# A two-layer hybrid encoder on eight cores: who issues a batch of copies, the pace of LayerNorm chains, and who casts two tiles

**Profile.** How to read it: one execution, slowest core, us unless ns; L and a number is a source line. 1 busy time by engine, 2 the same in 40 slices (tenths; PEclk the granted TensorE clock), 3 DMA queues, 4 the chain that set the end, 5 groups by cost and what they waited for, 6 DMA issues and landing times.

```text
span 1473.7 us, 25459 instructions; the slowest of 8 cores (1466.9 to 1473.7 us)
## 1 busy us (share of the span) xinstructions
PE 1384.7 (94%) x9666; PEld 934.5 (63%) x9666; DVE 956.1 (65%) x1607; ACT 781.1 (53%) x1378; POOL 164.1 (11%) x284
## 2 busy tenths in 40 slices
PE   4999579999999999999899999999999999999996
PEld 2667346666666666666566666666666666666676
DVE  4555568687832587862378768758876237979656
ACT  1445565877720577850155345338786008676345
POOL 2000111111100111110001110111111001121100
PEclk9999899999999999999999999999999999999998
DMA  9464233744445344445424543534445454575423
GB/s 139 54 118 143 70 104 49 117 82 72 72 68 79 50 78 78 74 78 79 73 44 65 79 72 58 79 66 80 78 72 86 71 88 75 95 129 106 80 47 78
DMA packets 76964, 118.88 MB, mean 81 GB/s; under 512 B 5520, under 2 KB 40128, under 8 KB 76848
## 3 DMA queue, kind: packets, MB, share of 16 engines
q0 software_dynamic: 59696, 99.82, 42.7%
q1 hardware_dynamic: 17152, 17.44, 5.0%
HBM read 200.21 MB, written 8.39 MB: 142 GB/s over the span
## 4 chain that ended last, share of the span: by engine, by line
PE 72%; DVE 14%; ACT 5%; issue 4%; SPq 3%; DMA 2%; POOL 0%; DVEq 0%; ACTq 0%; POOLq 0%
PE ps L431 50%; PE ps L648 15%; DVE hr L1101 3%; SPq L1592 3%; PE ps L688 2%; DVE hr L1104 2%; DMA hb<-xT 2%; PE ps L554 1%; PE ps L494 1%; DVE arena L1325 1%; DVE cb L1336 1%; DVE cb L1398 1%; DVE arena L1391 1%; ACT cb L972 1%; DVE arena L1408 1%
## 5 line engine op out<-in xcount | busy, mean ns | idle before, releaser
L431 PE MATMUL ps<-hb,ringA 128*128 128x344 bf16 (+9 forms) x5952 | 878.7, 310 | 45.0 <-DMA hb<-xT 21.1
L431 PEld LDWEIGHTS ps<-hb,ringA 128*128 128x128 bf16 x5952 | 584.1, 98 | 334.7 <-issue 50.8
L781 ACT ACTIVATE hb<-hr,PT 128x344 bf16<-128x344 f32 (+6 forms) x144 | 96.4, 672 | 289.8 <-DVE hr L1104 289.7
L648 PE MATMUL ps<-arena,ringB 128*128 128x344 bf16 (+5 forms) x1584 | 231.5, 307 | 1.4 <-DVE hr L1349 0.9
L911 ACT ACTIVATE gb<-ps,PT 128x344 bf16<-128x344 f32 (+5 forms) x264 | 144.4, 547 | 165.9 <-PE ps L431 157.3
L648 PEld LDWEIGHTS ps<-arena,ringB 128*128 128x128 bf16 x1584 | 153.0, 97 | 78.9 <-issue 3.0
L1456 POOL DMA_DIRECT2D ringA<-wA x130 | 92.9, 715 | 756.2 <-PE ps L431 592.3
L1349 DVE SCALAR_TENSOR_TENSOR hr<-hr,DT,ps 128x344 f32<-128x344 f32 (+5 forms) x72 | 40.4, 568 | 152.1 <-PE ps L648 152.1
L1336 DVE SCALAR_TENSOR_TENSOR cb<-gb,PT,cb 128x1017 f32<-128x1017 bf16 (+3 forms) x60 | 77.1, 1285 | 75.3 <-ACT cb L914 75.3
L1325 DVE SCALAR_TENSOR_TENSOR arena<-ps,PT,cb 128x330 bf16<-128x330 f32 (+3 forms) x180 | 94.8, 568 | 47.4 <-PE ps L431 37.6
L914 ACT ACTIVATE cb<-ps,DT,PT 128x330 f32<-128x330 f32 (+3 forms) x180 | 114.0, 634 | 0.0
(11 more groups left out here) (141 smaller groups left out, 1244.3 us busy)
## 6 DMA issues: line engine op xcount, KB each, us to landing
ringA<-wA POOLq DMA_DIRECT2D x130, 512.0 KB, 6.5
ringB<-wB POOLq DMA_DIRECT2D x27, 704.0 KB, 8.1
hb<-xT POOLq DMA_DIRECT2D x6, 688.0 KB, 33.4
hr<-xT SPq DMA_DIRECT2D x2, 2064.0 KB, 8.8
hr<-xT POOLq DMA_DIRECT2D x3, 1376.0 KB, 15.5
outT<-hr SPq DMA_DIRECT2D x2, 1376.0 KB, 6.6
hb<-wB POOLq DMA_DIRECT2D x10, 256.0 KB, 9.0
hr<-hr SPq DMA_DIRECT2D x64, 32.2 KB, 2.9
```

The costliest lines, as they stand in the source:

```text
L431: mm = pe.matmul(ps[b][:, 0:n], lhs(k), rhs(k), start=(k == 0), stop=(k == nk - 1))
L648: mm = pe.matmul(ps[where[e]][:, 0:b - a], ringB[:, (B0[s, h] + oc) % RB, k, :], hid[:, k, a - lo:b - lo], start=(k == 0), stop=(k == NFC ...
L781: act.activation(out=hb[:, c, it.a:it.b], in_=it.src(c), func=AF.Identity, bias=pcol(bname, off + c), scale=pcol(gname, off + c)) \
```

**Timings so far.**

| quantity | value |
|---|---|
| time, median | 1475.77 us |
| the profiled execution's own time | 1475.26 us |
| its span on the slowest core | 1473.7 us |
| TensorE matmuls busy | 1384.7 us (94%) |
| VectorE busy | 956.1 us (65%) |
| ScalarE busy | 781.1 us (53%) |
| GpSimd busy | 164.1 us (11%) |
| chain that ended last | PE 72%, DVE 14%, ACT 5%, issue 4%, SPq 3%, DMA 2% |

**Task.**

```python
# h: 16 meta tokens + 2048 tokens, 1024 channels; DEPTH 2, ALPHA = 4 ** 0.25
h0 = x @ w_in + b_in                               # layer 0 mixer, (L, 1536)
a = a_val * sigmoid(a_gate)                        # 512 channels
a = silu(layer_norm(dwconv31(a)))                  # Conformer half
p = (multiscale_pool(u) @ pool_w) * pool_scale     # pooling half, windows 2/4/8/16
m0 = concat([a, p]) @ w_out + b_out
m1 = (bg * dwconv3(cg * v)) @ w_out + b_out        # layer 1 mixer, bg, cg, v = h @ w_in + b_in
h = layer_norm(ALPHA * h + m)                      # after each mixer
g, v = split(h @ w_up + b_up)                      # ConvGLU, 2 x 2816
f = (silu(dwconv3(g)) * v) @ w_down + b_down
h = layer_norm(ALPHA * h + f)                      # after each ConvGLU
```

**Change tried.** GpSimd issues the copies back of two of the four phases (8 of each 16), SyncE the other two, with a semaphore for each issuer; whoever waited for one waits for both. GpSimd's copies of the second half stand behind its loads of `x` into `hr`. The chains that run beside a ConvGLU step every 3 units rather than every 4. In the first LayerNorm of mixer 0, tiles 1 and 2 are cast to bf16 by ScalarE alone; before, ScalarE cast the odd channel blocks of them and VectorE the even ones.

```diff
@@ -398,7 +398,7 @@
         return ("res", it.i, c, it.t)
 
     def cast_by_act(it, c):
-        return it.i == 0 and it.t < 3 and c % 2 == 1
+        return it.i == 0 and it.t < 3 and (it.t > 0 or c % 2 == 1)
 
     def pool_sum_ready(g, t):
         if g == 0:
@@ -449,7 +449,8 @@
             pe.wait_ge(*at("sq", it.key, it.nch - 1))
             if cast_by_act(it, it.nch - 1):
                 pe.wait_ge(*at("zb_act", it.key, it.nch - 1))
-                pe.wait_ge(*at("zb", it.key, it.nch - 2))
+                if not cast_by_act(it, it.nch - 2):
+                    pe.wait_ge(*at("zb", it.key, it.nch - 2))
             else:
                 pe.wait_ge(*at("zb", it.key, it.nch - 1))
             pe.wait_ge(*claim(it.bm, ("ln", it.key, "A", it.nch - 1)))
@@ -733,17 +734,17 @@
         m0_out0()
         m0_out1()
         bg.drain()
-        bg.begin(ln_chain(main_chain(0, 1)), base=8, stride=4)
+        bg.begin(ln_chain(main_chain(0, 1)), base=8, stride=3)
         ffn(0, 0)
-        bg.begin(ln_chain(main_chain(1, 0)), base=8, stride=4)
+        bg.begin(ln_chain(main_chain(1, 0)), base=8, stride=3)
         ffn(0, 1)
         bg.begin(ln_chain(main_chain(1, 1)), base=3)
         m1(0)
         bg.begin(ln_chain(main_chain(2, 0)), base=3)
         m1(1)
-        bg.begin(ln_chain(main_chain(2, 1)), base=8, stride=4)
+        bg.begin(ln_chain(main_chain(2, 1)), base=8, stride=3)
         ffn(1, 0)
-        bg.begin(ln_chain(main_chain(3, 0)), base=8, stride=4)
+        bg.begin(ln_chain(main_chain(3, 0)), base=8, stride=3)
         ffn(1, 1)
 
 
@@ -859,6 +860,7 @@
                     for g in (2 * q - 4, 2 * q - 3):
                         if h == 1 and g in (0, 8):
                             act.wait_ge(*at(f"back0{g // 8}", "all"))
+                            act.wait_ge(*at(f"back_pool0{g // 8}", "all"))
                         act.activation(out=cat4[:, g, :], in_=ac32(h, g), func=AF.Silu, bias=P4[:, 32 + g:33 + g], scale=P4[:, 16 + g:17 + g]) \
                             .wait_op(*at("ln", it.key, "B", q - 2), "sem-ge").then_inc(*done("cat4", h, g))
                 yield
@@ -1274,6 +1276,7 @@
 
         def natural(h, j):
             dve.wait_ge(*at(f"back{h}{j // 2}", "all"))
+            dve.wait_ge(*at(f"back_pool{h}{j // 2}", "all"))
             dve.tensor_copy(out=cat[:, j, HT * h:HT * (h + 1)].rearrange("p (m f) -> p f m", f=4), in_=back[:, h, j]).then_inc(*done("nat_dve", h, j))
 
         def m0_out():
@@ -1486,13 +1489,28 @@
                 pool.dma_start(out=ringA[:, TAIL_SLOT, 0, 0:(NFC - k0) * 128].rearrange("p (k m) -> p k m", k=NFC - k0),
                                in_=wB[8 + oc, :, k0:NFC, :]).then_inc(*done(f"slab{oc}", "all", by=16))
 
+        def back_dma(h):
+            for jp in range(2):
+                pool.wait_ge(*at("cat4", h, 8 * jp + 7))
+                if h == 0 and jp == 0:
+                    pool.wait_ge(*at("pmix", *MIXES[-1]))
+                for f in (2, 3):
+                    for i in range(4):
+                        pool.dma_start(out=back[32 * i:32 * i + 32, h, 2 * jp:2 * jp + 2, f, :],
+                                       in_=cat4[32 * f:32 * f + 32, 8 * jp + i:8 * jp + 8:4, :]) \
+                            .then_inc(*done(f"back_pool{h}{jp}", "all" if (f, i) == (3, 3) else (f, i), by=16))
+
         def m0_out():
+            back_dma(0)
             pool.wait_ge(*at("conv", 1, 15))
             pool.wait_ge(*at("back01", "all"))
+            pool.wait_ge(*at("back_pool01", "all"))
             for t in range(3, NT):
                 pool.dma_start(out=hr[:, :, t * TT:(t + 1) * TT], in_=xT[:, :, t * TT:(t + 1) * TT]).then_inc(*done(f"xr{t}", by=16))
+            back_dma(1)
             for j in range(2):
                 pool.wait_ge(*at("back10", "all"))
+                pool.wait_ge(*at("back_pool10", "all"))
                 pool.tensor_copy(out=cat[:, j, HT:T].rearrange("p (m f) -> p f m", f=4), in_=back[:, 1, j]).then_inc(*done("nat_pool", 1, j))
             load_a(A0["out0"] + 7)
 
@@ -1587,11 +1605,11 @@
         def back_dma(h):
             for jp in range(2):
                 sp.wait_ge(*at("cat4", h, 8 * jp + 7))
-                for f in range(4):
+                for f in range(2):
                     for i in range(4):
                         sp.dma_start(out=back[32 * i:32 * i + 32, h, 2 * jp:2 * jp + 2, f, :],
                                      in_=cat4[32 * f:32 * f + 32, 8 * jp + i:8 * jp + 8:4, :]) \
-                            .then_inc(*done(f"back{h}{jp}", "all" if (f, i) == (3, 3) else (f, i), by=16))
+                            .then_inc(*done(f"back{h}{jp}", "all" if (f, i) == (1, 3) else (f, i), by=16))
         back_dma(0)
         back_dma(1)
         n_out = 0
```

**Outcome.** Slower: a run takes 1.8% more time than it did.

The changed kernel takes 1501.47 us (median; before 1475.67 us beside it), a ratio of 1.018 with a 95% interval of 1.0146 to 1.0214: about 26 us slower. The profiled execution took 1500.24 us, and its slowest core spans 1498.7 us.

The account below looks back on a forecast made before the run. The prediction took TensorE to bound the kernel, busy 1384.7 of 1473.7 us, so only its waits could be won. Its terms, 7 + 4 + 2 + 10 - 6 = 17 us, were cut to 16: 1460 us, range 1449 to 1470.

Parts of the forecast that it names:

- Copies and casts: Mixer 0: two issuers for the copies back and eight casts moved to ScalarE win 7 + 4 + 2 us.
- the wait for the reordering copy: Mixer 0: TensorE waits 9.5 us for this copy; with two issuers of the copies back, 7 us of it go.
- the waits behind the residual additions: 6.5 us of TensorE waits, mostly from a later VectorE wait for copies back; two issuers win 4 us.
- a higher clock and fewer casts on VectorE: Less idling keeps TensorE's clock up, and ScalarE takes eight casts from busy VectorE: together 2 us.
- the risk that was named: Second half: GpSimd's copies follow three large loads of x, so part of the gain may stay behind them.
- The waits for hb: ConvGLU half ends: TensorE waits 12.3 us while chains drain; at stride 3 they end earlier, so 9.9 us can go.
- The price: Up projection: about ten more chain steps load busy VectorE; 6 us of new TensorE waits over four halves.
- The other side: Up projections and copies behind x loads: 20 us of new waits, about 1482 us; slower by over 2% got chance 0.02.

**Why the prediction was wrong.**

The forecast was 1460 us, in a range of 1449 to 1470; measured were 1501.47 us. The main cause: stepping the LayerNorm chains every 3 units instead of every 4 costs about 39 us. With the pace alone put back the kernel takes 1466.07 us, a ratio of 0.9917 to the kernel before, against 1.018 with it. With nothing but the pace changed in the kernel before, the spans free of a lowered clock grew by 36 us. The prediction had the pace win 4 us: 10 us of waits removed, less a price of 6.

**Copies and casts: 13 us forecast, 12 measured.** The forecast was 7 us off the wait for the reordering copy, 4 off the waits behind the residual additions, and 2 for a higher clock and fewer casts on VectorE. The sum held, its terms less so, and that it held is in part luck. The wait for the reordering copy fell by 3.8 us (9.5 to 5.7), not 7, the waits behind the residual additions by 4.6 (6.5 to 1.9), not 4, and 3.5 us came from a row not counted: TensorE had also waited for the convolution's bf16 copies (6.8 to 3.3), which stand on VectorE behind the same reordering copies. The 2 us show in no row: with the pace put back, TensorE was busy 1384.4 us, and 1384.7 before. That GpSimd's second half of the copies stands behind its loads of x, the risk that was named, cost TensorE no wait.

**The waits for hb: 9.9 us forecast, 9.9 measured** (12.3 to 2.4). The prediction counted that at every 4 units the 43 steps of a chain outlast the 156 units of a half, and that at every 3 they end after 137. That was right, and the three waits that hung on a drained chain are gone.

**The price: 6 us forecast, and here the prediction fails.** The step was "about ten more steps move into the up projection, where VectorE is already busy", and its price was read from VectorE's busy share. VectorE's busy time in the first half's up projection rose by 7 us (from 118.4 in 150.5 us to 125.4 in 161.4); the forecast was a rise of some 12, to 128, from a stretch of 146 us that left out the end of the up projection. But what the pace cost had little to do with it:

- 19.4 us in four waits, one per ConvGLU half. TensorE takes the statistics matmul of the chain in its own order. In the first half it now comes to it 3.3 us earlier, while VectorE's sum of squares, which it reads, is ready 1.8 us later, behind work that waited 2.60 us for ScalarE; the matmul then stood 5 us with all up-projection matmuls behind it. The trace of the kernel before already had the number that would have told: the sum ended 0.3 us before that matmul started (0.25 to 0.83 us in the four halves), so nothing could be taken from this distance. Nothing in the totals shows it, since a margin of 0.3 us leaves no wait. The Trainium skill, "TensorE: Matmul & The Clock Gate", Step-by-step: what each phase is for, says that matmuls stay in program order and only weight loads are pulled ahead; the trace agrees, as no matmul of the up projection starts in the 5.01 us before the late one. One more step between sum and matmul, at the same pace and with the same work, brought these waits to 4.1 us and the kernel to 1479.20 us: 23 us, waits and lowered clock together.
- 14.5 us more of short waits for VectorE's products (4.7 to 19.2). This is the kind that was forecast, at more than twice the 6 us. It goes with the pace (4.6 us with the pace put back) and stays with the added step (19.8). Whether it is the load or again the place of the chain's sums in a block was not separated; VectorE is idle for more than a fifth of the first half's up projection.
- 2.8 to 6.2 us, by core, for the last weight slabs. The chain that ends earlier lets the third output store go 0.7 us before the slab loads instead of some 10 us after them, and the slabs land in 14.8 us instead of 8.1. With the step added, holding the store back took the ratio to before from 1.0024 to 0.9970, 8 us. No part of the prediction looked at what an earlier end of the chain would set off.

The account in the trace: 19.4 + 14.5 + 6 of new waits, less 9.9 for hb, is 30 us; the other 9 of the measured 39 us are lowered clock behind the waits, for TensorE was busy 1393.2 us in the changed kernel and 1384.4 with the pace put back, for the same 9666 matmuls. With the added step and the held store together the kernel takes 1471.78 us. The 8 us (by the ratios, 0.9970 and 0.9917) that still part it from the kernel with the pace put back are near the 15.4 us of product waits and 4.1 us for the sum less the 10 us for hb.

**The other side** was named: 1482 us, with VectorE falling behind in every up projection and GpSimd's copies sitting behind the loads of x. Of this only the first part occurred, as the 14.5 us of product waits; the copies behind the loads cost no wait, and the 5 us waits and the store were not foreseen. A chance of 0.02 for slower by over 2% was too small for a result of 1.018 whose interval reaches 1.0214.

**What to carry to other kernels.**

When background work is re-paced, look at each place where an in-order engine asks another for something, and read from the trace how long before the request the answer was ready; a margin of 0.3 us that shows as no wait at all is the first thing a faster pace spends, and the engine that stands there holds all its foreground work. Busy share does not tell of it: VectorE was idle for more than a fifth of the first half's up projection, in which TensorE stood 5 us for its sum. And ask what ends earlier: a transfer that starts sooner may meet one that the critical path needs.

**What the runs showed of the hardware.**

A wait of TensorE of 5 us cost more than itself: in the 10 us after the four waits the granted clock averaged 0.84, 0.83, 0.75 and 0.75, and 59, 57, 53 and 53 matmuls fitted where 71 had in the kernel before. In those 10 us TensorE was busy for 9.89 us or more, so this share of the loss is in no row of waits; it shows in TensorE's busy time.

Two issuers did not halve the copies' time. SyncE's 64 copies alone landed at a median of 1.9 us after issue; with GpSimd issuing half of them, SyncE's took 3.4 us and GpSimd's 4.5 us, and the span in which SyncE issued its share fell from 57 to 40 us only. That span also holds waits for the data to copy.
